# Taking the maximum for two heads later ahead of VectorE's other pieces in every attention

### What does this kernel compute?

```python
def attend(qblk):
    s = jnp.einsum('bqhgd,bkhd->bhgqk', qblk, k).astype(jnp.float32) * scale
    p = jax.nn.softmax(s, axis=-1).astype(v.dtype)
    return jnp.einsum('bhgqk,bkhd->bqhgd', p, v)
```

### What does the change do?

In the loop over heads of VectorE's part of every attention, the call that takes the maximum of head h + 2 changes places with the call of the other pieces of head h. No instruction is added or left out, and the other engines' programs are the same.

```diff
                     last.then_inc(*mark("probs", a, h))
                     if h > 1 and (h - 1) % per == 0:
                         low((h - 1) // per - 1)
-                    between(h)
                     if h + 2 < n:
                         maxima(h + 2)
+                    between(h)
                 if per == 1:
                     low(n - 2)
```

### Where does the old version spend its time?

The page is one execution under the profiler, slowest core; times in us unless marked ns, Lnnn a source line. Parts: engine busy times, 40 slices in busy tenths (PEclk is TensorE's granted clock), DMA queues, the critical chain, the costliest instruction groups (busy, mean ns, idle before and its releaser), DMA issues.

```text
span 1598.4 us, 26635 instructions
## 1 busy us (share of the span) xinstructions
PE 1477.8 (92%) x10992; PEld 1373.3 (86%) x10992; DVE 1170.6 (73%) x1877; ACT 693.7 (43%) x1101; POOL 87.6 (5%) x38
## 2 busy tenths in 40 slices
PE   1999999999999989999999999999998787799998
PEld 1999989798999989998896889999756566699998
DVE  6888978767787788886666665655754655589998
ACT  2443444444343443343545343444435644444443
POOL 0000000000000000010000000000000200023443
PEclk8999999999999999999999999999997889899999
DMA  9977773265776646756322445454212113235442
GB/s 394 416 313 295 297 288 133 79 242 206 305 293 272 245 184 284 279 200 277 152 82 84 162 168 217 179 198 172 79 74 82 69 58 127 80 119 197 170 187 80
DMA packets 32327, 309.29 MB, mean 194 GB/s; under 512 B 3496, under 2 KB 5800, under 8 KB 7504
## 3 DMA queue, kind: packets, MB, share of 16 engines
q1 hardware_dynamic: 32208, 307.60, 50.0%
HBM read 306.53 MB, written 1.06 MB: 192 GB/s over the span
## 4 chain that ended last, share of the span: by engine, by line
PE 83%; DVE 10%; ACT 4%; issue 2%; DMA 1%; SPq 0%; POOL 0%; DVEq 0%; ACTq 0%
PE bank L756 13%; PE bank L628 12%; PE bank L624 12%; PE bank L625 12%; PE bank L674 6%; PE bank L676 6%; PE bank L679 6%; PE bank L641 2%; PE bank L594 2%; DVE WL L1605 1%; PE bank L833 1%; DVE tmp L1623 1%; PE bank L822 1%; DMA PR<-in_stream 1%; PE bank L845 1%
## 5 line engine op out<-in xcount | busy, mean ns | idle before, releaser
L1605 DVE TENSOR_TENSOR WL<-ring,WH 128x1024 fp32r<-128x1024 f32 x398 | 477.4, 1221 | 76.4 <-ACT WH L1125 74.0
L1125 ACT ACTIVATE WH<-ring 128x1024 fp32r<-128x1024 f32 x420 | 429.5, 1053 | 132.0 <-PE bank L756 49.3
L624 PE MATMUL bank<-XH,WH 128*128 128x256 f32 x1680 | 410.2, 283 | 1.4 <-ACT WH L1125 1.4
L625 PE MATMUL bank<-XL,WH 128*128 128x256 f32 x1680 | 407.8, 281 | 0.0
L624 PEld LDWEIGHTS bank<-XH,WH 128*128 128x128 f32 x1680 | 316.2, 188 | 7.6 <-issue 6.0
L625 PEld LDWEIGHTS bank<-XL,WH 128*128 128x128 f32 x1680 | 316.2, 188 | 1.0 <-issue 1.0
L628 PE MATMUL bank<-XH,WL 128*128 128x256 f32 x1680 | 234.3, 282 | 2.9 <-DVE WL L1605 2.9
L628 PEld LDWEIGHTS bank<-XH,WL 128*128 128x128 f32 x1680 | 214.2, 188 | 3.3 <-DVE WL L1605 3.3
L674 PE MATMUL bank<-GH,WH 128*128 128x256 f32 x840 | 203.7, 280 | 1.6 <-DVE GL L1730 1.6
L676 PE MATMUL bank<-GL,WH 128*128 128x256 f32 x840 | 203.5, 280 | 0.0
L1198 ACT ACTIVATE SG<-bank 128x256 f32<-128x256 f32 x88 | 33.8, 384 | 387.3 <-PE bank L628 364.2
(11 more groups left out here) (295 smaller groups left out, 1783.5 us busy)
## 6 DMA issues: line engine op xcount, KB each, us to landing
ring<-in_stream SPq DMA_DIRECT2D x133, 1536.0 KB, 6.4
scr<-in_stream SPq DMA_DIRECT2D x15, 1536.0 KB, 10.8
PR<-in_stream SPq DMA_DIRECT2D x15, 1536.0 KB, 8.0
att<-in_stream SPq DMA_DIRECT2D x15, 1536.0 KB, 10.3
ring<-in_stream SPq DMA_DIRECT2D x9, 1024.0 KB, 4.9
ring<-in_stream SPq DMA_DIRECT2D x11, 512.0 KB, 3.5
kf_mix<-in_stream SPq DMA_DIRECT2D x2, 1536.0 KB, 16.2
con<-in_consts SPq DMA_DIRECT2D x1, 2000.0 KB, 16.2
```

The costliest lines, as they stand in the source:

```text
L624: pe.matmul(o, part(WH, u, k), XH[:, k, :], start=(k == 0), stop=False)
L625: pe.matmul(o, part(WH, u, k), XL[:, k, :], start=False, stop=False)
L1125: act.activation(part_all(WH, u), raw(u), ACT.Copy).then_inc(*mark("high", u))
L1605: dve.tensor_tensor(part_all(WL, u), raw(u), part_all(WH, u).bitcast(F32), ALU.subtract)\
```

### How fast was the old version?

| what | us |
|---|---|
| time, median of 3 (lowest to highest) | 1599.53 (1597.41 to 1601.89) |
| the profiled execution's own time, and its span | 1600.39, 1598.4 |
| busy: PE, DVE, ACT, POOL | 1477.8, 1170.6, 693.7, 87.6 |
| maximum over a head's scores (L1891, 20 of them) | 13.7, 0.684 each |
| negation of the maximum (L1895 12 of them, L1893 8 of them) | 0.169 and 0.221 each |
| scaling of half a head's probabilities (L1916, 56 of them) | 18.1, 0.365 each |
| PE waiting at the turning (L845) for the scaling (L1916), whole span | 32.1 in 14 waits |
| of it in 282 to 332 (attention a) | 2.8 in 2 |
| in 838 to 880 (most of attention c) | 3.5 in 2 |
| in 1232 to 1290 (attention m) | 21.1 in 6 |
| in 1366 to 1378 (attention e) | 4.5 in 3 |

### Did it help?

New time over old: 1.007, so slower.

The changed kernel takes 1609.94 us (median of 11, 1606.69 to 1621.76) against 1599.94 us before (median of 11, 1597.41 to 1602.31). The ratio is 1.007, with a 95% interval of 1.005 to 1.0089: slower by 10 us in the medians. The profiled execution took 1609.94 us, with a span of 1608.0 us against 1598.4.

The account below looks back on a forecast made before the run. TensorE was taken to set the pace in the attentions, without slack at the turning. Terms of 2.6 (m), 3.8 (a) and 3.0 (c) made +9.4 us, a little less for overlooked slack: 1608.0 us, range 1601.0 to 1614.0.

Parts of the forecast that it names:

- Attention c: At heads 3 and 5, products after the scores and maximum begin 1.5 us late in effect: +3.0 us.
- Attention a: Later scalings cost +1.3 us at two heads with a convolution factor and about +0.6 at two with a gate: +3.8.
- factor heads: Two heads of attention a: maximum, convolution factor, split and scaling end at 302.0, turning began at 300.75; +1.3 us each.
- gate heads: Two heads of attention a where VectorE's pieces apply a gate: about +0.6 us each.
- Attention m: VectorE's wait costs 1.6 us at heads 1, 2, 5; savings of 0.85 at 0, 3 and perhaps 0.5 at 4: +2.6.
- The sum: 2.6 + 3.8 + 3.0 = +9.4 us over attentions m, a and c; overlooked slack takes a little off.
- The other side: Earlier maxima let ScalarE run ahead, shrinking attention m's waits and keeping TensorE's clock up: about 1594 us; faster by over 0.3%: 0.07.

### Why the prediction came out near

The forecast was 1608.0 us, slower by 8.5; measured were 1609.94 us, slower by 10.0 (ratio 1.007, 1.005 to 1.0089).

**The main cause.** TensorE computes the scores of head h + 2 only after it has turned the probabilities of head h, so they can't be there when VectorE has just scaled those probabilities. With the maximum first, VectorE stands still until they are (43.2 us in all against 8.7). Before, it did splits, convolutions and products meanwhile. At heads where those pieces fill the time that TensorE needs for a head, the next scaling comes too late, and TensorE waits: 42.4 us at the turning against 32.1, while its busy time stays the same (1477.4 and 1477.8 us). With TensorE's scores put ahead of the turning and the changed order kept, the kernel took 1589.7 us; with the same scores and the old order 1594.8. So the order costs 10 us with late scores and nothing with early ones. With the exchange only at the heads where VectorE has few pieces the kernel took 1599.0 us, no slower than before.

**Attention c (the dense one): right.** Forecast were 3.0 us, 1.5 at each of the two heads with spectrum products. Their turnings waited 1.71 and 1.73 us instead of 0.23, and the stretch became 3.1 us longer; with the exchange in c alone the kernel lost 2.3 us (0.02% to 0.21%).

**Attention a (the windowed one): right in place, too small in size.** Forecast were 3.8 us: 1.3 at each of the two heads where VectorE's pieces compute a convolution factor, and 0.6 at each of the two heads where they apply a gate. With the exchange in a alone the kernel lost 5.4 us (0.22% to 0.48%), and the stretch of a grew by 6.3.

- The factor heads lost 1.4 and 1.9 us from one turning to the next. The forecast of 1.3 came from the first, where TensorE had already waited 0.45 us before the change. At the second it hadn't waited, so the whole of VectorE's lateness was new.
- The gate heads lost 1.5 and 1.3 us. Their turnings show no wait, as TensorE ran at its lower clock ahead of them. But VectorE's scaling ended only 0.57 and 0.54 us before them, so at full clock they would have waited, and VectorE alone would have cost about 1.1 and 0.9 (an estimate from these rows). The 0.6 was too small for that.
- The lower clock behind a wait was left out of the sum. It slowed the projection behind each new wait by 1.6 us, of which about 0.4 reached the next turning. In the changed kernel it cost more at one place: behind the first wait of 1.86 us the turning and the scores ran at it too (2.07 us instead of 1.13 for the scores), VectorE waited 3.25 us for them, and the next turning came 8.75 us after the last, against 5.67 before. The Trainium skill, "TensorE: Matmul & The Clock Gate", Part 1, says that idle time throttles the array to half its clock; this trace agrees at this place, with a mean granted clock of 0.57 in the 8 us behind the wait of 1.86.

**Attention m (the latent one): right at heads 0 to 3, wrong at 4 and 5, and its sum not borne out by the time.** Forecast were +4.8 us at heads 1, 2 and 5 and -2.2 at 0, 3 and 4. From one turning to the next the profiles give +1.42 at head 1 and +1.40 at head 2 (1.6 each forecast; a wait of VectorE for ScalarE of 0.27 fell away), and -0.79 at head 0 and -1.33 at head 3, where the maximum slipped into a wait for ScalarE (0.85 each forecast). At head 4 the wait for GpSimd was to hide the maximum and save 0.5. It saved 0.06: GpSimd started 1.45 us after the turning instead of 0.74, the scans start when its first product is done, and the scaling behind them ended 9.2 us after the turning in both profiles (1263.69 to 1272.91 before, 1273.66 to 1282.82 after). TensorE, spared the lower clock that had followed its wait of 3.26, only got to that end sooner and waited 4.02 us there instead of 1.20. The lower clock followed that longer pause, the next scores took 1.91 us instead of 1.03, and VectorE stood 2.98 us for them; so head 5 lost 2.48, where 1.6 were forecast. In all that is +3.1, which is also what the stretch of m grew by with the exchange in m alone (in the changed kernel it grew by 1.8, with a last piece at full clock that had run at half before). But the time with m alone rose only by 0.3 us (-0.09% to +0.08%). The forecast of +2.6 is near what the trace shows and above what the times allow; why they differ is open.

**The sum.** The three forecasts make 9.4 us, of which 0.9 were taken off for slack that no row named. No such gain is seen: the parts alone cost 5.4 + 2.3 + 0.3 = 8.0 us, all together 10.0; the rest is within what the intervals allow and wasn't taken apart. By the times, the total came out near because a was forecast too small and m too large, so the closeness is partly luck.

**The other side.** The way to a faster kernel was that earlier maxima shrink the waits of m until the clock stays up. It happened at one place (3.26 became 1.92, and the scores after it took 1.03 us instead of 1.91), and the wait for GpSimd swallowed it.

### What carries over to other kernels?

Before an instruction is moved forward on an engine, look at what produces its input, and when: if the producer starts only when this engine has finished the instruction just before, the move buys a standstill as long as the producer's chain (here 1.68 us a head in attention m). Pieces placed in that gap are free; the same pieces behind it cost time at those heads where they, the standstill and the moved instruction together outlast the other engine's work (the exchange at the other heads left the time at 1599.0 us). Where the consumer must come early, move the producer first: with the scores ahead of the turning the changed order went from 10 us above the kernel before to 10 us below it.

### What did the hardware show that was not expected?

**Short pauses and the clock.** In attention a, waits of 1.86 to 1.88 us were followed by matmuls at the lower clock, in the changed kernel and in the one with a alone. In c, waits of 1.71 and 1.73 us were not, and in m one of 1.90 us was not. The same turning at the start of a, with the same wait of 2.30 us, was followed by the lower clock in the profiles of the kernel before and of the one with a alone (the scores behind it took 2.07 us), and not in the one with c alone (1.13 us). So the price of a pause isn't its length alone. The spread of the times goes with the clock: the 11 executions of the changed kernel range over 15 us, those before over 5, and its two longest (1619.83 and 1621.76 us) have the lowest mean granted clock, 0.950, against 0.961 in one of 1606.99 us.

**A small VectorE instruction held by GpSimd.** In attention m of the changed kernel one negation over 128 x 2 elements took 1.62 us, against 0.16 in the other seven. The timelines of GpSimd and VectorE there:

```profile
1275.11 2.41 POOL L1574 TENSOR_TENSOR scr<-scr 128x1024 f32<-128x1024 f32 x1 [568.61 <-ACT scr L1518]
...
1275.91 1.62 DVE L1893 TENSOR_TENSOR small<-small,rates 128x2 f32<-128x2 f32 x1
```

It ends at 1277.53, when GpSimd's product ends (1275.11 + 2.41 = 1277.52). With the exchange in m alone the two end together again (1267.08 and 1267.07). The Trainium skill, "SBUF — State Buffer", section "Who interferes with whom", says that a VectorE instruction with two SBUF inputs contends with a GpSimd instruction that reads SBUF, and that the ports they share are an exclusive lock; the trace agrees, 1.62 against 0.16 us.
